# Linear attention and output projection of the second block in a new order: block 0 ahead of block 1, the scores of both directions added on GpSimd

### What does this kernel compute?

```python
def gla_outputs(q, k, v, loga, s_start):
    ...
    att = jnp.einsum('bhctd,bhcsd->bhcts', q * jnp.exp(b - ref), k * jnp.exp(ref - b))
    att = jnp.where(tri, att, 0.0)
    return (jnp.einsum('bhcts,bhcse->bhcte', att, v)
            + jnp.einsum('bhctd,bhcde->bhcte', q * jnp.exp(b), s_start))

def mix_out(ml_h, ml_o, gla_h, gla_r, ml_g, gla_g, w_out, dtype):
    ml = jax.nn.sigmoid(ml_o) * head_rms(ml_h, ml_g)
    gl = jax.nn.silu(gla_r) * head_rms(gla_h, gla_g)
    return (jnp.concatenate([ml, gl], axis=-1) @ w_out).astype(dtype)

def second_block(...):
    ...

        y, yc = token_mixer(h, hc, ...)
        x = x + g1 * y
        h2 = rms_norm(x, norm2_g[layer]) * (1.0 + sc2) + sh2
        x = x + g2 * peer_ffn(h2, peer_wq[layer], peer_keys[layer], peer_u[layer], peer_v[layer])
    return rms_norm(x, norm_f_g)
```

### Which lines change?

The order of the mLSTM's outputs becomes block 1, 0, 0, 1, so that block 0 is done before the last one, and its third output uses the second's scores of queries and keys. GLA's masked scores of both directions are added by GpSimd and multiplied with the values once; each output's products then form one accumulation per block (`linear_outputs`), and the zeroing of the banks goes. Gates, squares, scaling and turns are done block by block, block 0 first; GpSimd multiplies the sigmoid of `gla_r` with `gla_r`, in place of a Silu on ScalarE. Low halves of the weight tiles are made at other places: the fourth tile's by GpSimd, the third's by VectorE in the mLSTM. Some loads wait for other events.

```diff
-        OUTS = ((0, 2), (1, 2), (0, 3), (1, 3))
+        OUTS = ((1, 2), (0, 2), (1, 3), (0, 3))
+        SCORES_OF = (1, 2, 2, 3)
         TURN_MIXER = (4, 5, 6, 7, 4, 5, 6, 7)
...
+            state(0, 2, 4)
             decay(2)
             e.wait_ge(*last_moved.next())
             intra(1)
-            scores(2)
             w = next_tile()
             tokens("GR10", w, 0, 256, 0)
...
             def weights(n):
-                e.wait_ge(*qk_full.next())
+                e.wait_ge(qk_full.sem, SCORES_OF[n])
                 e.wait_ge(*decay_done.next())
...
             output(0)
-            weighted_values(1, 2)
+            weighted_values(0, 2)
             decays(2)
             weights(1)
             evacuate(e, "V", "MO10", "MO11")
+            low_half(e, SECOND["out"][0], 0)
             e.wait_ge(inter_full.sem, 4)
-            state_moved(1, 2, 4, last_moved)
-            lows(e, next(tiles))
-            output(1)
+            state_moved(0, 2, 4, last_moved)
+            low_half(e, SECOND["out"][0], 1)
             weights(2)
             decays(3)
-            evacuate(e, "V", "GR10")
+            output(1)
             low_half(e, SECOND["out"][1], 0)
             outputs_read(2)
+            low_half(e, SECOND["out"][1], 1)
             weights(3)
             outputs_divided(2)
-            low_half(e, SECOND["out"][1], 1)
-            output(3)
-            evacuate(e, "V", "GR11")
+            low_half(e, SECOND["out"][2], 0)
+            e.wait_ge(intra_full.sem, 8)
+            gated_outputs(e, 0)
+            outputs_read(3)
+            low_half(e, SECOND["out"][2], 1)
+            gla_vector(e, lambda: outputs_divided(3))
...
             decayed(2)
             own_keys(1)
+            highs_upto(e, SECOND["out"][2].n + 1)
             evacuate(e, "S", "GR10")
             own_keys(2)
             decayed(3)
-            highs_upto(e, SECOND["out"][2].n + 1)
+            gate_of_outputs(e, 0)
+            e.wait_ge(gla_keys.sem, 2)
+            gate_of_values(e, 0)
             own_keys(3)
+            gate_of_outputs(e, 1)
+            squares_of_heads(e, 0)
             evacuate(e, "S", "GR11")
         N_USES = len(USES)
...
+        def gate_of_outputs(e, b):
+            for j in range(2):
+                e.wait_ge(*read_of(f"MO{j}{b}"))
+            e.activation(MO[:, b, :], MO[:, b, :], ACT.Sigmoid).then_inc(*hg_done.up())
+        def gate_of_values(e, b):
+            for j in range(2):
+                e.wait_ge(*read_of(f"GR{j}{b}"))
...
+        def gated_outputs(e, b):
+            e.wait_ge(hg_done.sem, MO_AT[b])
+            e.wait_ge(hm_done.sem, 3 + b)
+            e.tensor_tensor(OO[:, b, 0:512].rearrange("p (q n) -> p q n", q=2), HMV[:, b, :, :],
+                            MO[:, b, :].rearrange("p (q n) -> p q n", q=2), ALU.mult).then_inc(*v_step.up())
...
+        def heads_turn(e, b):
+            e.wait_ge(oo_done.sem, ML_SCALED[b])
+            if b == 0:
+                e.wait_ge(carried.sem, 4)
+            else:
+                e.wait_ge(ot_low.sem, OT_BEFORE + 8)
+            for k in range(4):
+                last = e.transpose(head_turned(b, k), OO[:, b, k * 128:(k + 1) * 128], IDENT)
+            last.then_inc(*heads_turned.up())
+        CARRIED = {(1, 5): 1, (1, 6): 2, (1, 7): 3, (0, 5): 4, (0, 6): 5, (0, 7): 6}
+        CARRIES = [((0, 4), (1, 6), (0, 5), (1, 7)), ((1, 4), (0, 6), (1, 5), (0, 7))]
+        def linear_outputs(e, b):
+            e.wait_ge(pool_made.sem, SUMMED_AT[b])
+            e.wait_ge(copy_s.sem, 4)
+            e.wait_ge(carried.sem, max(CARRIED[x] for x in CARRIES[b] if x in CARRIED))
+            for f in range(2):
+                for h in range(2):
+                    o, r = PB[6 + h][:, (2 * b + f) * 128:(2 * b + f + 1) * 128], slice(64 * h, 64 * h + 64)
+                    m = 2 * f + h
+                    e.matmul(o, AT[0][b][:, m, :], GV[:, b, m * 128:(m + 1) * 128], start=True, stop=False)
+                    for i, (d, n) in enumerate(CARRIES[b]):
+                        ch = CHUNKS[d][n]
+                        x = ch % 2
+                        y = e.matmul(o[64 * x:64 * x + 64, :], QE[d][r, f, ch * 64:(ch + 1) * 64], SS[d][n - 4][r, f, :],
+                                     start=False, stop=i > 1)
+            y.then_inc(*carry_read.up())
...
-            e.wait_ge(zeroed.sem, 2)
-            e.wait_ge(heads_read.sem, HEADS_BEFORE + 4)
-            for h in range(2):
-                e.matmul(PB[6 + h][:, :].rearrange("p (i n) -> p i n", i=2), ZR1, ZR, start=True, stop=False)
             e.wait_ge(gla_keys.sem, 2)
             for d in (1, 0):
-                if d == 0:
-                    e.wait_ge(*read_of("GR10"))
-                    e.wait_ge(*read_of("GR11"))
-                    e.wait_ge(hm_done.sem, 4)
                 for g in (1, 0):
+                    if d == 0:
...
-            def own(b):
-                for d in range(2):
-                    for m in range(4):
-                        c = (2 * b + m // 2) * 128
-                        e.matmul(PB[6 + m % 2][:, c:c + 128], AT[d][b][:, m, :], GV[:, b, m * 128:(m + 1) * 128],
...
+            e.wait_ge(intra_read.sem, 8)
             pairs(0)
-            for d in (1, 0):
-                e.wait_ge(copy_s.sem, 2 - d)
-                context(d)
+            context(1)
+            e.wait_ge(copy_v.sem, 1)
+            add(1, 4)
+            context(0)
+            e.wait_ge(add_full.sem, 2)
+            add(1, 5)
             e.wait_ge(copy_v.sem, 2)
-            add(4)
+            add(0, 5)
+            e.wait_ge(copy_s.sem, 3)
+            add(1, 6)
+            e.wait_ge(copy_s.sem, 4)
+            add(0, 4)
             e.wait_ge(pair_done.sem, 1)
-            own(0)
             pairs(1)
-            e.wait_ge(carried.sem, 2)
-            add(5)
-            carry(4)
-            e.wait_ge(carried.sem, 4)
-            add(6)
-            carry(5)
-            e.wait_ge(pair_done.sem, 2)
-            own(1)
-            mix_turn(e)
-            carry(6)
-            carry(7)
-        def gla_vector(e):
-            for d in (1, 0):
+            e.wait_ge(add_full.sem, 5)
+            add(0, 6)
+            e.wait_ge(heads_read.sem, HEADS_BEFORE + 4)
+            linear_outputs(e, 0)
+            heads_turn(e, 0)
...
+            copied(1)
+            copied(0)
+            e.wait_ge(pool_made.sem, MASKED_BEFORE + 1)
             masked(0)
-            e.wait_ge(*squares.next())
-            mean_squares(e, TT, R8[:, 0:8])
-            low_half(e, SECOND["out"][2], 0)
-            update(4)
+            head_means(e, 0)
+            update(e, 1, 4)
+            update(e, 1, 5)
+            update(e, 1, 6)
+            update(e, 0, 4)
+            scaled_outputs(e, 0)
...
             for d in (1, 0):
                 e.wait_ge(copy_full.sem, 2 * (1 - d) + 1)
                 e.activation(KST[d][:, 2:4, :].rearrange("p b t -> p (b t)"), PB[2 * d + 1][:, :],
                              ACT.Copy).then_inc(*copy_s.up())
-            e.activation(TT.rearrange("p (b q n) -> p b q n", b=2, q=2), HMV, ACT.Square).then_inc(*squares.up())
+                if d == 1:
+                    gate_of_values(e, 1)
+            sqrt_ready(e)
             for d in (1, 0):
-                e.wait_ge(add_full.sem, 2 - d)
-                e.activation(SS[d][0].rearrange("p f t -> p (f t)"), PB[2 * d + 1][:, 0:256], ACT.Copy).then_inc(*carried.up())
-            sqrt_ready(e)
-            sqrt_scalar(e, R8[:, 0:8])
-            e.activation(GR, GR, ACT.Silu).then_inc(*gated.up())
+                e.wait_ge(add_full.sem, CONTEXT_AT[d])
+                e.activation(SS[d][0].rearrange("p f t -> p (f t)"), PB[2 * d + 1][:, 0:256], ACT.Copy).then_inc(*copy_s.up())
+            sqrt_scalar(e, R8[:, 0:4])
             highs_upto(e, SECOND["out"][3].n + 1)
-            sqrt_ready(e)
...
+            def gate(b):
+                e.wait_ge(hg_done.sem, SG_AT[b])
+                gv = GR[:, b, :].rearrange("p (j n) -> p j n", j=2)
+                e.tensor_tensor(gv, gv, SG[b], ALU.mult).then_inc(*pool_made.up())
+            def both_directions(b):
+                e.wait_ge(pair_done.sem, b + 1)
+                e.tensor_tensor(AT[0][b], AT[0][b], AT[1][b], ALU.add).then_inc(*pool_made.up())
+            def low(x):
+                t, q = SECOND["out"][3], slice(4 * x, 4 * x + 4)
+                e.wait_ge(high_done.sem, t.splits)
+                e.tensor_tensor(t.l[:, q, :], t.raw[:, q, :], t.h[:, q, :].bitcast(F32),
+                                ALU.subtract).then_inc(*pool_made.up())
             e.wait_ge(intra_full.sem, 8)
-            e.memset(AT_PLACE, 0.0).then_inc(*bias_masked.up())
+            e.memset(AT_PLACE, 0.0).then_inc(*pool_made.up())
+            gate(0)
+            gate(1)
+            both_directions(0)
+            low(0)
+            both_directions(1)
+            low(1)
...
             gate(0)
```

(183 more changed lines are left out.)

130 lines of the change are left out of this document (30 added, 100 removed).

### What did one profiled run look like?

How to read it: one execution, slowest core, us unless ns; L and a number is a source line. 1 busy time by engine, 2 the same in 40 slices (tenths; PEclk the granted TensorE clock), 3 DMA queues, 4 the chain that set the end, 5 groups by cost and what they waited for, 6 DMA issues and landing times.

```text
span 1882.9 us, 26539 instructions
## 1 busy us (share of the span) xinstructions
PE 1760.6 (94%) x10480; PEld 1385.9 (74%) x10480; DVE 1339.9 (71%) x2634; ACT 850.3 (45%) x1636; POOL 306.0 (16%) x343
## 2 busy tenths in 40 slices
PE   9999999999999999999999999999999777777776
PEld 8999997999999999979999899865555323322222
DVE  7676678777677766787777698887775567575745
ACT  6344557543353335575343664545443233332324
POOL 0000212000000002210000000043344343433331
PEclk9999999999999999999999999999999998999999
DMA  9675552667556754436665443699999999999997
GB/s 323 211 240 202 178 179 90 216 232 267 173 199 234 265 176 160 163 123 246 218 233 175 90 135 96 238 393 418 410 420 422 421 422 421 422 421 422 421 421 309
DMA packets 197781, 508.67 MB, mean 270 GB/s; under 512 B 10435, under 2 KB 143895, under 8 KB 161048
## 3 DMA queue, kind: packets, MB, share of 16 engines
q1 hardware_dynamic: 160488, 238.51, 37.6%
q0 software_dynamic: 37168, 268.45, 34.4%
HBM read 505.87 MB, written 1.06 MB: 269 GB/s over the span
## 4 chain that ended last, share of the span: by engine, by line
PE 70%; DMA 20%; DVE 7%; ACT 2%; issue 1%; POOL 0%; SPq 0%; DVEq 0%; ACTq 0%
DMA HIF<-in_c_experts,BIG 16%; PE PB L322 13%; PE PB L323 13%; PE PB L324 13%; PE PB L2837 8%; PE PB L642 4%; PE PB L641 4%; PE PB L640 4%; DMA HTF<-in_c_experts,BIG 3%; PE PB L2763 2%; DVE HIF L3124 1%; PE PB L1143 1%; PE PB L1185 1%; PE PB L1187 1%; PE PB L1186 1%
## 5 line engine op out<-in xcount | busy, mean ns | idle before, releaser
L280 DVE TENSOR_TENSOR LOWS<-RAW,HIGH 128x2048 fp32r<-128x2048 f32 (+2 forms) x130 | 298.8, 2305 | 41.7 <-ACT HIGH L268 41.1
L322 PE MATMUL PB<-HTR,HIGH 128*128 128x256 f32 (+1 forms) x1072 | 306.4, 286 | 0.6 <-DVE LOWS L300 0.4
L323 PE MATMUL PB<-HTR,HIGH 128*128 128x256 f32 (+1 forms) x1072 | 305.4, 285 | 0.0
L324 PE MATMUL PB<-HTR,LOWS 128*128 128x256 f32 (+1 forms) x1072 | 305.0, 284 | 0.0
L268 ACT ACTIVATE HIGH<-RAW 128x2048 fp32r<-128x2048 f32 (+3 forms) x138 | 264.6, 1923 | 71.4 <-DMA RAW<-in_ffn_w_gate 29.7
L322 PEld LDWEIGHTS PB<-HTR,HIGH 128*128 128x128 f32 x1072 | 202.6, 189 | 5.9 <-DVE LOWS L280 0.7
L323 PEld LDWEIGHTS PB<-HTR,HIGH 128*128 128x128 f32 x1072 | 200.9, 187 | 4.5
L324 PEld LDWEIGHTS PB<-HTR,LOWS 128*128 128x128 f32 x1072 | 201.1, 188 | 2.2
L3216 ACT ACTIVATE BIG<-BIG 128x2 f32<-128x2 f32 (+1 forms) x168 | 33.9, 202 | 360.6 <-DVE BIG L3124 360.4
L2837 PE MATMUL PB<-HIF,BIG 128*128 128x512 f32 x340 | 163.1, 607 | 32.5 <-ACT BIG L3227 32.5
L2837 PE MATMUL PB<-RAW,BIG 128*128 128x512 f32 x340 | 162.3, 604 | 26.4 <-ACT BIG L3227 26.3
(11 more groups left out here) (492 smaller groups left out, 3980.7 us busy)
## 6 DMA issues: line engine op xcount, KB each, us to landing
RAW<-in_ffn_w_up SPq DMA_DIRECT2D x32, 1024.0 KB, 5.6
RAW<-in_ffn_w_down SPq DMA_DIRECT2D x32, 1024.0 KB, 5.0
RAW<-in_ffn_w_gate SPq DMA_DIRECT2D x31, 1024.0 KB, 5.5
RAW<-in_w_in SPq DMA_DIRECT2D x22, 1120.0 KB, 5.6
RAW<-in_c_wmod SPq DMA_DIRECT2D x20, 1024.0 KB, 4.9
BIG<-in_ffn_w_gate SPq DMA_DIRECT2D x12, 1024.0 KB, 6.1
BIG<-in_ffn_w_up SPq DMA_DIRECT2D x12, 1024.0 KB, 8.3
BIG<-in_ffn_w_down SPq DMA_DIRECT2D x12, 1024.0 KB, 4.9
```

The lines of the kernel that those rows point to most:

```text
L280: e.tensor_tensor(u.l, u.raw, u.h.bitcast(F32), ALU.subtract).then_inc(*low_done.up())
L322: e.matmul(o, lh, rh, start=k == 0, stop=False)
L323: e.matmul(o, lh, rl, start=False, stop=False)
L324: last = e.matmul(o, ll, rh, start=False, stop=k == len(ls) - 1)
```

### How long did it take before?

| Stretch (us) | length | PE busy | DVE busy | ACT busy | DMA share |
|---|---|---|---|---|---|
| 1156 to 1176, mLSTM | 20 | 20.00 | 14.54 | 10.49 | 0.37 |
| 1176 to 1184, end of mLSTM | 8 | 8.00 | 7.04 | 4.88 | 0.00 |
| 1184 to 1208, GLA, projection | 24 | 22.84 | 22.84 | 16.82 | 0.62 |
| 1208 to 1218, projection | 10 | 9.97 | 8.17 | 4.40 | 0.94 |
| 1218 to 1236, first queries | 18 | 17.34 | 13.47 | 5.20 | 0.86 |
| 1300 to 1860, gathers | 560 | 456.33 | 359.47 | 204.78 | 1.01 |

### Did it help?

About level: a run takes 0.35% more time than it did.

The changed kernel took 1892.63 us, the median of 5 runs (1888.23 to 1893.51), against 1885.22 us before: ratio 1.0035, with a 95% interval of 1.0024 to 1.0046. It is slower; 1882.0 us had been forecast. The five times lie in two groups, 1888.23 and 1888.37 us, and 1892.63 to 1893.51 us. The profiled execution is of the first (span 1886.6 us, before 1882.9 us), so that it can show only about half of the loss, 3.7 of 7.4 us.

The account below looks back on a forecast made before the run. TensorE and VectorE were taken to bound it up to about 1215 us, full DMA queues from the first gather. Filling 0.6 + 2.4 = 3.0 us of idle DMA gave 1885.2 - 3.0 = 1882.2, say 1882.0 us; range 1879.3 to 1885.0.

Parts of the forecast that it names:

- TensorE's work falls by 3.6 us: Before the first gather: third scores, bank zeroing and one direction of masked scores times values go, together 3.6 us of TensorE.
- The 2.05 us for one direction of the scores times values: In GLA's linear outputs: eight of the sixteen matmuls of each 2.05 us group go, 2.05 us in all.
- Block 0's projection ends 3 us earlier: Ahead of the first gather: projection ends about 3 us earlier, gather issued near 1222 us instead of 1225.21 us.
- The loads start at about the same time: Eight 1 MB loads of queries and keys, behind the last linear output, still begin at about 1200.52 us.
- Only the empty DMA time ahead of the gathers can be won or lost: Before the first gather: the end comes forward only by idle DMA time, 0.6 + 2.4 = 3.0 us; later bytes don't change.
- The way to the slower side was put on GpSimd and ScalarE, at 1888 us: GpSimd's sums or ScalarE's gates delay block 0, outputs and loads 3 us later: 1888 us; slower by over 0.2%: 0.07.

### Why was the prediction wrong?

The main cause: the changed kernel sets a 128-row product between every four 64-row products of its linear outputs (GLA's summed scores times values, and the queries' products with the carried states). TensorE then can't overlap one head's carried products with the other's: four of them take 0.58 us, and the 128-row product before them 0.39 to 0.42 us, where each of eight in a row takes 0.24 to 0.25 us in the kernel before. So the outputs of both blocks take 7.96 us instead of 6.00 us, although half of the 128-row products are gone. With only that order changed, so that two 128-row products come first and then eight 64-row ones, the outputs take 4.93 us (2.48 + 2.45) and the kernel 1886.88 us instead of 1892.63 us: 1.0008 of the kernel before, with an interval that holds 1. Grouping or mixing the 64-row products among themselves in the kernel before, with no 128-row product between them, left eight of them at 0.43 to 0.44 us.

The Trainium skill, "TensorEngine Tiling (Array Packing)", Key Properties, says that a change of the tiling mode drains TensorE, while tiles of one mode run in parallel. These runs agree: eight carried products take 0.60 us where four had taken 0.58 us, once half of the changes were gone.

Point by point:

- **TensorE's work falls by 3.6 us.** This is the first step that failed. The third scores (0.89 us) and the zeroing (0.69 us) did go. The 2.05 us for one direction of the scores times values were counted as a saving at the price of the old order; the new order cost 1.96 us more than the old one (7.96 - 6.00).
- **Block 0's projection ends 3 us earlier.** This is the second: what TensorE saves was taken to bring block 0 forward, and waits for VectorE were put at nothing. Counted from an mLSTM product ahead of the dropped third scores, the projection began 1.85 us earlier, but with block 1's linear outputs (3.98 us) inside it, and its last product came 2.16 us later. TensorE, which had waited 1.6 us from 1182 to 1225 us, now waited 4.2 us, all of it for VectorE: for its states, scaling, halves and updates of block 0. 1.96 us of products and 2.6 us of waits, less 0.69 us for the zeroing and the 0.72 us that the dropped scores brought, make 3.2 us, of the 3.48 us by which the first gather comes later. With the products in the better order the outputs are 1.07 us shorter than before the change, and TensorE waits 5.3 us for VectorE; the first gather still comes 1.46 us later. So even with a large part of the counted saving made real, the kernel is not faster.
- **The loads start at about the same time.** They started 5.85 us later by the profiles' clocks (1206.37 against 1200.52 us), 5.05 us counted from that product, because their wait for the last linear output now stands behind half of the mLSTM's part of block 0's projection and both slow outputs. They ended at about the time of the late gather's issue (the DMA share falls from 0.91 to 0.30 at 1229.5 us). TensorE's waits name only VectorE and no load, but no run separates what the late loads alone would cost.
- **Only the empty DMA time ahead of the gathers can be won or lost.** This held: the gathers ran at 421 GB/s as before, the empty time stayed in front of the first of them, and the 3.48 us by which that came later became 3.7 us in the span.
- **The way to the slower side was put on GpSimd and ScalarE, at 1888 us.** The faster executions of the changed kernel took 1887.7 to 1888.4 us, but by another way, so that the nearness of that figure is luck. GpSimd did hold VectorE up: a scaling of 128x512 took 2.65 us beside GpSimd's subtraction and 0.68 us beside a memset. Without the subtraction, the first gather stayed (44.52 against 44.60 us after a memset of GpSimd's behind the last mLSTM product, both with the better order of products). That was not on the path. The Trainium skill, "GPSIMD Engine Reference", Specifications, says that GpSimd shares its SBUF interfaces with VectorE and contends with VectorE's instructions of two SBUF inputs; this trace agrees, with 2.65 against 0.68 us.
- **Not foreseen at all: TensorE's clock.** The first profile accounts for 3.7 of the 7.4 us. The rest is the second group of times, 7 of 13 runs with the slow linear outputs (the changed kernel, and that kernel without GpSimd's low halves), on average 5.1 us above the first. The one profile taken in it, of the variant without GpSimd's low halves, shows the granted clock at 0.51 from 1195 to 1205 us and the first gather 4.0 us later. That the other six fell in the same way is not shown; their mean granted clocks fit it, 0.990 on average over the seven and 0.9935 over the six faster ones. Before the fall TensorE had waited 0.86 us for VectorE and then run slow outputs for 1.4 us. With the better order the wait in front is the same (0.88 us), and none of 20 runs was above 1887.67 us. So the slower group goes with the order of the products; what in it the chip reacts to was not tried.

What remains open is the rest of the first gather's delay with the better order, 1.46 us counted from ahead of the dropped scores. The measured times of the two variants with this order were 1.5 and 1.4 us above the kernel before, within what the runs can tell from none. The trace shows TensorE waiting for VectorE, 0.9, 1.0, 1.2 and 1.4 us, but no run took one of these waits away.

### What carries over to other kernels?

Work saved on TensorE must be priced in the order in which it will run: put products that use the whole array together, and those that use a part of it together, and count the changes between the two. When work is cut into halves to start the first one earlier, look for what had filled TensorE's waits until then, and for who waits for the end of the second half. When times fall into two groups, get a profile of each before explaining the mean.

### What did the runs show of the hardware that had not been expected?

- Behind other 64-row products, eight products of 64 rows and 64 columns took 0.43 to 0.44 us in three orders, by row half, by direction and mixed; four of them between two 128-row products took 0.58 us, and eight between 128-row products 0.60 us.
- The granted clock of TensorE fell to its lower level (0.50 from 1195.5 to 1205.5 us) although TensorE was recorded busy for 10.13 of the 11 us before, and was 1.00 again behind it; an execution of the changed kernel with the same products on TensorE shows 1.00 from 1184 to 1216 us.
- A subtraction on GpSimd made a VectorE instruction that ran beside it 1.97 us longer (2.65 against 0.68 us); a memset on GpSimd did not.
